# Delta rule levels of a hybrid decoder step: four heads in one copy and one subtraction, instead of two halves of two heads

**Profiler page.** How to read it: one execution, slowest core, us unless ns; L and a number is a source line. 1 busy time by engine, 2 the same in 40 slices (tenths; PEclk the granted TensorE clock), 3 DMA queues, 4 the chain that set the end, 5 groups by cost and what they waited for, 6 DMA issues and landing times. The chain is left out here.

```text
span 2607.3 us, 32747 instructions
## 1 busy us (share of the span) xinstructions
PE 2395.6 (92%) x12561; PEld 1449.0 (56%) x12561; DVE 745.8 (29%) x1524; ACT 487.2 (19%) x1331; POOL 461.5 (18%) x603
## 2 busy tenths in 40 slices
PE   8999998997879999699589999999499999999997
PEld 6446654886856656466466666544344444444443
DVE  2016342553556665344400000011411111111110
ACT  2101111332124555333100000010000000000000
POOL 1044121221311111200300000011112222222212
PEclk9999999998569999799789999999699999999999
DMA  5000300001300000465461000121579889889995
GB/s 171 33 32 33 128 12 1 2 2 38 66 1 2 1 2 1 121 180 158 126 178 33 2 31 33 51 92 62 216 271 317 315 314 314 315 317 321 317 318 160
DMA packets 185819, 331.66 MB, mean 127 GB/s; under 512 B 33989, under 2 KB 81614, under 8 KB 185486
## 3 DMA queue, kind: packets, MB, share of 16 engines
q1 hardware_dynamic: 161430, 293.38, 33.0%
q0 software_dynamic: 16096, 30.40, 4.2%
q10 hardware_dynamic: 8160, 6.07, 0.8%
HBM read 307.78 MB, written 51.37 MB: 138 GB/s over the span
## 5 line engine op out<-in xcount | busy, mean ns | idle before, releaser
L2535 PE MATMUL psum<-f_W,f_xT 128*128 128x512 f32 x1024 | 449.4, 597 | 6.1 <-DMA f_W<-w_up 4.6
L2535 PEld LDWEIGHTS psum<-f_W,f_xT 128*128 128x128 f32 x1024 | 192.8, 191 | 242.5 <-issue 231.7
L2044 PE MATMUL psum<-hT,x_wg 128*128 128x344 f32 x768 | 227.9, 455 | 4.4 <-DMA x_wg<-w_in 4.4
L2546 PE MATMUL psum<-f_W,f_aT 128*128 128x512 f32 x512 | 225.1, 593 | 1.1 <-DVE f_aT L2597 1.1
L379 PE MATMUL psum<-w,hT 128*128 128x512 f32 (+3 forms) x576 | 225.8, 550 | 0.0
L2044 PEld LDWEIGHTS psum<-hT,x_wg 128*128 128x128 f32 x768 | 146.8, 191 | 81.2 <-DMA x_wg<-w_in 4.5
L379 PE MATMUL psum<-hT,w 128*128 128x344 f32 x576 | 168.9, 454 | 0.0
L379 PEld LDWEIGHTS psum<-w,hT 128*128 128x128 f32 (+1 forms) x576 | 102.5, 181 | 114.3 <-issue 107.9
L2546 PEld LDWEIGHTS psum<-f_W,f_aT 128*128 128x128 f32 x512 | 94.8, 190 | 108.5 <-issue 107.1
L2586 DVE TENSOR_TENSOR f_a<-f_sg,psum 128x512 f32<-128x512 f32 x32 | 22.0, 687 | 443.7 <-ACT f_sg L2566 443.7
L1581 ACT ACTIVATE a_P<-psum,a_nmax 128x512 f32<-128x512 f32 (+4 forms) x256 | 122.8, 493 | 125.1 <-DVE a_nmax L1499 84.8
(11 more groups left out here) (506 smaller groups left out, 3241.7 us busy)
## 6 DMA issues: line engine op xcount, KB each, us to landing
f_W<-w_gate SPq DMA_DIRECT2D x32, 2048.0 KB, 14.8
f_W<-w_up SPq DMA_DIRECT2D x32, 2048.0 KB, 20.9
f_W<-w_down SPq DMA_DIRECT2D x32, 2048.0 KB, 9.6
k_stage<-cache_nsa SPq DMA_DIRECT2D x128, 192.0 KB, 2.5
w<-w_in SPq DMA_DIRECT2D x6, 2048.0 KB, 8.0
x_wg<-w_in SPq DMA_DIRECT2D x8, 1024.0 KB, 11.4
x<-x_prompt SPq DMA_DIRECT2D x8, 512.0 KB, 5.6
o_w<-w_out SPq DMA_DIRECT2D x2, 2048.0 KB
```

The lines of the kernel that those rows point to most:

```text
L2044: ins = nc.tensor.matmul(PS[b + i][:, 0:n], wg[q % 3][:, k, i, c:c + P], hT[:, k, t0:t0 + n], start=(k == 0), stop=(k == KD - 1))
L2535: ins = nc.tensor.matmul(PS[bank][:, :], xT[par][:, k, :], w[par][:, k, :], start=(k == 0), stop=(k == KD - 1))
L2546: ins = nc.tensor.matmul(PS[5 + half][:, :], aT[:, k, :], wd[par][:, k, 512 * half:512 * half + 512], start=(k == 0), stop=(k == 3))
```

**Starting point.**

| what | value |
|---|---|
| median of 3 runs | 2609.46 us (2608.59 to 2614.34) |
| the profiled execution | 2609.07 us, its span 2607.3 us |
| TensorE matmul busy | 2395.6 us, 92% of the span |
| VectorE busy | 745.8 us, 29% |
| ScalarE busy | 487.2 us, 19% |
| GpSimd busy | 461.5 us, 18% |
| from 475 to 625 us (150 us, chunks of the delta rule) | TensorE 136.88, VectorE 77.55, ScalarE 54.98, GpSimd 39.06 us busy; granted clock 1.00 of full speed |

**Reference program.**

```python
A = jnp.where(strict, jnp.einsum('bhncd,bhnsd->bhncs', kb, k) * dmask, 0.0) + jnp.eye(C, dtype=k.dtype)
u = lax.linalg.triangular_solve(A, v * beta[..., None], left_side=True, lower=True, unit_diagonal=True)
w = lax.linalg.triangular_solve(A, kb * jnp.exp(Gc)[..., None], left_side=True, lower=True, unit_diagonal=True)
...
def step(S, xs):
    u_c, w_c, qg_c, qk_c, kd_c, gl_c = xs
    v_new = u_c - jnp.einsum('bhcd,bhde->bhce', w_c, S)
    o_c = jnp.einsum('bhcd,bhde->bhce', qg_c, S) + jnp.einsum('bhcs,bhse->bhce', qk_c, v_new)
    S = S * jnp.exp(gl_c)[..., None, None] + jnp.einsum('bhcd,bhce->bhde', kd_c, v_new)
    return S, o_c
```

**Patch.** Each level has one product W of four heads, one copy of it, one product Z of four heads and one subtraction. W, and later X, lies in bank 4; Z, and later Y, in bank 6. Pairs of semaphores become single ones. X and Y are treated in the same way. The matmuls, their sizes and the work in the gaps are the same.

```diff
@@ -603,10 +603,10 @@
     with ctx:
         sem = L.signals.named("g_")
         gsum_done, gcol_ready, rows_tp, grow_done, kk_done, qk_done = map(sem, ("gsum", "gcol", "rows_tp", "grow", "kk", "qk"))
-        w_done, w_copied, z_done, tu_done = ([sem(f"{n}{i}") for i in range(2)] for n in ("w", "w_copied", "z", "tu"))
+        w_done, w_copied, z_done, tu_done = map(sem, ("w", "w_copied", "z", "tu"))
         mask_done, first_mask, t_init, u_init, low_ready, diag_ready, zeroed, s_scaled, vb_ready = map(
             sem, ("mask", "first_mask", "t_init", "u_init", "low", "diag", "zeroed", "s_scaled", "vb"))
-        x_done, x_copied, y_done, off_ready = ([sem(f"{n}{i}") for i in range(2)] for n in ("x", "x_copied", "y", "off"))
+        x_done, x_copied, y_done, off_ready = map(sem, ("x", "x_copied", "y", "off"))
         first_tp, wT_done, wT_copied, vnew_done, vnew_copied, o_done, qs_scaled, s_done, s_ready = map(
             sem, ("first_tp", "wT", "wT_copied", "vnew", "vnew_copied", "o", "qs_scaled", "s", "s_ready"))
         sums_done, d_in, d_exp, a_ready, qkd_ready, kv_ready, o_ready, dve_step, col_done, s_stored, small_ready = map(
@@ -637,7 +637,6 @@
         bc = lambda m: m.unsqueeze(1).to_broadcast(H4)
         bc64 = lambda m: m.unsqueeze(1).to_broadcast(C4)
         c4 = lambda ps: ps.rearrange("p (h n) -> p h n", h=DH)
-        bank = (PS[4], PS[6])
         col = lambda m: m.unsqueeze(2).to_broadcast(H4)
 
         @block.tensor
@@ -690,8 +689,7 @@
 
             def wT_product(c):
                 pe.wait_ge(zeroed, 2)
-                for half in range(2):
-                    pe.wait_ge(off_ready[half], c + 1)
+                pe.wait_ge(off_ready, c + 1)
                 pe.wait_ge(diag_ready, c + 1)
                 for h in heads:
                     ins = nc.tensor.matmul(PS[3][:, hs[h]], kbg[c % 2][:, h, :], U_of(c, h), start=True, stop=True)
@@ -743,43 +741,35 @@
             for c in range(NT):
                 for l in range(NL):
                     pe.wait_ge(mask_done, NL * c + l + 1)
-                    for half in range(2):
-                        if l:
-                            pe.wait_ge(tu_done[half], NL * c + l)
-                        else:
-                            pe.wait_ge(u_init, c + 1)
-                        for x in range(2):
-                            h = 2 * half + x
-                            for r in (up, dn):
-                                ins = nc.tensor.matmul(bank[half][r, 64 * x:64 * x + 64], B[l % 2][r, h, :], V_of(c, h, r), start=True, stop=True)
-                        ins.then_inc(w_done[half], 1)
+                    if l:
+                        pe.wait_ge(tu_done, NL * c + l)
+                    else:
+                        pe.wait_ge(u_init, c + 1)
+                    for h in heads:
+                        for r in (up, dn):
+                            ins = nc.tensor.matmul(PS[4][r, 64 * h:64 * h + 64], B[l % 2][r, h, :], V_of(c, h, r), start=True, stop=True)
+                    ins.then_inc(w_done, 1)
                     gap(c, (l, 0))
                     if l == 0:
                         pe.wait_ge(t_init, c + 1)
-                    for half in range(2):
-                        pe.wait_ge(w_copied[half], NL * c + l + 1)
-                        for x in range(2):
-                            h = 2 * half + x
-                            for r in (up, dn):
-                                nc.tensor.matmul(bank[half][r, 128 + 64 * x:192 + 64 * x], Wb[r, h, :], T_of(c, h, r), start=True, stop=True)
-                            for r in (up, dn):
-                                ins = nc.tensor.matmul(bank[half][r, 256 + 64 * x:320 + 64 * x], T_of(c, h, r), Wb[r, h, :], start=True, stop=True)
-                        ins.then_inc(z_done[half], 1)
+                    pe.wait_ge(w_copied, NL * c + l + 1)
+                    for h in heads:
+                        for r in (up, dn):
+                            nc.tensor.matmul(PS[6][r, 64 * h:64 * h + 64], Wb[r, h, :], T_of(c, h, r), start=True, stop=True)
+                        for r in (up, dn):
+                            ins = nc.tensor.matmul(PS[6][r, 256 + 64 * h:320 + 64 * h], T_of(c, h, r), Wb[r, h, :], start=True, stop=True)
+                    ins.then_inc(z_done, 1)
                     gap(c, (l, 1))
                 pe.wait_ge(low_ready, c + 1)
-                for half in range(2):
-                    pe.wait_ge(tu_done[half], NL * (c + 1))
-                    for x in range(2):
-                        h = 2 * half + x
-                        ins = nc.tensor.matmul(bank[half][up, 384 + 64 * x:448 + 64 * x], low[c % 2][dn, h, :], V_of(c, h, dn), start=True, stop=True)
-                    ins.then_inc(x_done[half], 1)
+                pe.wait_ge(tu_done, NL * (c + 1))
+                for h in heads:
+                    ins = nc.tensor.matmul(PS[4][up, 256 + 64 * h:320 + 64 * h], low[c % 2][dn, h, :], V_of(c, h, dn), start=True, stop=True)
+                ins.then_inc(x_done, 1)
                 gap(c, (NL, 0))
-                for half in range(2):
-                    pe.wait_ge(x_copied[half], c + 1)
-                    for x in range(2):
-                        h = 2 * half + x
-                        ins = nc.tensor.matmul(bank[half][up, 64 * x:64 * x + 64], T_of(c, h, up), X[up, h, :], start=True, stop=True)
-                    ins.then_inc(y_done[half], 1)
+                pe.wait_ge(x_copied, c + 1)
+                for h in heads:
+                    ins = nc.tensor.matmul(PS[6][up, 64 * h:64 * h + 64], T_of(c, h, up), X[up, h, :], start=True, stop=True)
+                ins.then_inc(y_done, 1)
                 gap(c, (NL, 1))
             for f in (wT_product, new_values, query_state, output_and_state):
                 f(NT - 1)
@@ -788,7 +778,7 @@
         def _(pool):
             def mask(c, l):
                 if NL * c + l >= 2:
-                    pool.wait_ge(w_done[1], NL * c + l - 1)
+                    pool.wait_ge(w_done, NL * c + l - 1)
                 nc.gpsimd.tensor_tensor(B[l % 2][:, :, :], bc64(C[f"level{LV[l]}"]), A[c % 2][:, :, :], ALU.mult).then_inc(mask_done, 1)
 
             def start(c):
@@ -799,7 +789,7 @@
                 nc.gpsimd.tensor_tensor(Bf[:, :, :], bc64(C["level1"]), A[c % 2][:, :, :], ALU.mult).then_inc(first_mask, 1)
                 pool.wait_ge(first_mask, c + 1)
                 if c >= 2:
-                    pool.wait_ge(y_done[1], c - 1)
+                    pool.wait_ge(y_done, c - 1)
                 nc.gpsimd.tensor_tensor(TU[c % 2][:, 0], bc64(C["ident64"]), Bf[:, :, :], ALU.subtract).then_inc(t_init, 1)
                 mask(c, 0)
                 mask(c, 1)
@@ -883,10 +873,8 @@
                 nc.vector.tensor_tensor(S[:, :, :], S[:, :, :], v4(PS[5]), ALU.add).then_inc(s_ready, 1)
 
             def off_diagonal(c):
-                for half in range(2):
-                    dve.wait_ge(y_done[half], c + 1)
-                    nc.vector.tensor_scalar(UF[c % 2][up, 2 * half:2 * half + 2, 64:P], bank[half][up, 0:128].rearrange("p (h n) -> p h n", h=2),
-                                            -1.0, None, ALU.mult).then_inc(off_ready[half], 1)
+                dve.wait_ge(y_done, c + 1)
+                nc.vector.tensor_scalar(UF[c % 2][up, :, 64:P], c4(PS[6][up, 0:256]), -1.0, None, ALU.mult).then_inc(off_ready, 1)
 
             sums(0)
             decays(0)
@@ -894,10 +882,9 @@
             first(0)
             for c in range(NT):
                 for l in range(NL):
-                    for half in range(2):
-                        dve.wait_ge(z_done[half], NL * c + l + 1)
-                        tu = TU[c % 2][:, :, 2 * half:2 * half + 2, :].rearrange("p i h n -> p i (h n)")
-                        nc.vector.tensor_tensor(tu, tu, bank[half][:, 128:384].rearrange("p (i n) -> p i n", i=2), ALU.subtract).then_inc(tu_done[half], 1)
+                    dve.wait_ge(z_done, NL * c + l + 1)
+                    tu = TU[c % 2][:, :, :, :].rearrange("p i h n -> p (i h n)")
+                    nc.vector.tensor_tensor(tu, tu, PS[6][:, :], ALU.subtract).then_inc(tu_done, 1)
                     if l == 0:
                         scaled_keys_and_values(c)
                     if l == 1:
@@ -950,13 +937,11 @@
                 ins.then_inc(qs_scaled, 1)
 
             def copy_x(c):
-                for half in range(2):
-                    act.wait_ge(x_done[half], c + 1)
-                    nc.scalar.copy(X[up, 2 * half:2 * half + 2, :], bank[half][up, 384:512].rearrange("p (h n) -> p h n", h=2)).then_inc(x_copied[half], 1)
+                act.wait_ge(x_done, c + 1)
+                nc.scalar.copy(X[up, :, :], c4(PS[4][up, 256:512])).then_inc(x_copied, 1)
 
             def diagonal(c):
-                for half in range(2):
-                    act.wait_ge(tu_done[half], NL * (c + 1))
+                act.wait_ge(tu_done, NL * (c + 1))
```

(5 more changed lines are left out.)

**Outcome.** The edit cost 0.85% of the run time.

The changed kernel takes 2631.99 us, median of 4 runs (2631.69 to 2637.23), against 2609.31 us (2608.59 to 2614.34) for the kernel before: 22.7 us more, a ratio of 1.0085 with a 95% interval of 1.0073 to 1.0098. It is slower, as forecast, but by half as much again as forecast, and 1 us above the range.

The account below looks back on a forecast made before the run. The handoff chain of TensorE, VectorE and ScalarE was taken to bound the kernel: 1.86 us a chunk, 15 us in 8 chunks, some 2 us for the end chunks, less slack: about 15 us, 2624.5 us, range 2617.5 to 2631.

Parts of the forecast that it names:

- the loss of the first and the last chunk: The stage's two end chunks, with empty gaps: some 2 us added, then let go against slack in TensorE's chain.
- the term behind gate rows: Gap of a level filled by the short product of gate rows: 0.2 us more per chunk.
- The mechanism: In each level, VectorE's subtraction under Z and ScalarE's copy under W lose their overlap: 0.74 us more where gaps are empty.
- The chain at a bare level: End of Z to next Z with no gap work: subtraction, W and copy in series, 1.96 us instead of 1.22.
- The full chunk: One chunk's levels plus X to Y: 0.74, 0.2, about 0.26 twice and 0.4, in all 1.86 us more.
- the wait for the decayed keys: Where TensorE already waits for VectorE's later work: VectorE ends 0.26 us later, counted about 0.26 us twice per chunk.
- from X to Y: After a chunk's levels: half the product and a longer copy, 0.4 us more per chunk.
- The strongest other way: Over 40 levels, VectorE's and ScalarE's queues bind, not latency: 8.4 and 6.4 us saved, near 2601 us; faster: chance 0.04.

**Why the direction was right and the size wrong.**

In each of the five levels of a chunk TensorE makes a product W, ScalarE copies it, TensorE makes Z from the copy, and VectorE subtracts Z; X and Y follow in the same manner. The main cause of the 22.7 us: the change gives up two overlaps in a chain of TensorE, VectorE and ScalarE in which each waits for the one before. With two halves VectorE subtracted heads 0 and 1 while TensorE made Z of heads 2 and 3, and W followed Z's end by 0.15 us; with one subtraction TensorE waits 0.88 us for it. Only making the two old subtractions wait for the whole of Z made the kernel 13.9 us slower, with nothing merged; merging the subtractions alone made it 13.5 us slower, merging the copies alone 8.8 us (its trace had a lower clock at the head of the stage). A full cycle of a chunk shows it with the clock at 1.00 in all: 23.27 us before, 23.83 with one copy, 24.77 with one subtraction, 25.32 with both, and 24.40 with the two late subtractions.

The forecast was 15 us. What failed is the sum: the loss of the first and the last chunk was put at some 2 us and then dropped as slack, the term behind gate rows was too small, and TensorE's clock stood in no term.

Point by point:

- **The mechanism** was forecast as it is. The prediction said that VectorE's start under Z and ScalarE's start under W would be lost, that a subtraction of 128x512 takes 0.68 us (it takes 0.687) and a copy of 128x256 0.37 us (0.372). The chain at a bare level was put at 1.96 us in place of 1.22, and measured 2.03. The 0.07 us lie in one handoff: the prediction gave 0.05 us from VectorE's end to W, and it took 0.14 (557.27 + 0.69 to 558.10); the trace before has 0.15 there (543.22 + 0.42, the mean of one subtraction, to 543.79).
- **The full chunk** was put at 1.86 us more and measured 2.05. The steps of a steady chunk, each the time between the starts of two products of TensorE, show where: Z to W at the two empty gaps +0.73 and +0.74, of which 0.47 is given back at once at the second, where TensorE had to wait for VectorE anyway; +0.27 at the wait for the decayed keys; +0.37 behind gate rows, where the prediction had 0.2; +0.34 from X to Y (0.4); +0.08 from W to Z. The term behind gate rows is the one that was too small: that product of 0.65 us doesn't cover VectorE's 0.69 and the two handoffs, and TensorE waits 0.30 us behind it.
- **The first and the last chunk** were the term that failed most. The prediction gave them "some 2 us" beyond a full chunk's loss and then let that go as slack. With the wait at the head filled, so that the clock stayed up there, the head with the first chunk lost 4.1 us and the last chunk with the tail 4.6 (0.9 of it a product at the lower clock), together 4.7 more than two full chunks. There the gaps that hide a handoff elsewhere are empty: in the first chunk there is no chunk before to work on, in the last none that follows. In the first chunk the step from Z to W grew by 0.73 or 0.74 us three times and by 0.38 once, and the step from W to Z by about 0.33 three times, where a full chunk has only 0.08 for that.
- **The clock** was left out. TensorE idles for 3.0 us at the head of the stage, and then the granted clock was 0.51 in the kernel before at 450 to 454 us and 1.00 from 458 us on; in the changed kernel it was 0.50 from 454 to 466 us and 1.00 from 470 us on. It is the lower of the two levels, 1.2 GHz in place of 2.4. With 11 products filled into that wait the clock was at 1.00 through the head of both kernels, and the loss of the stage fell from 24.1 to 21.1 us. So 3.0 us of the stage's loss in those executions is the clock at the head. That the filling is what kept it up is likely but not shown, as the kernel with only the subtractions merged kept it without filling. In the medians the clock's part isn't seen either: with the products filled in, the two kernels differ by 24.7 us, without them by 22.7.
- **The sum for the stage**, as the differences between these traces split it: 8 x 2.05 = 16.4 us for the chunks, 4.7 for the ends, 3.0 for the clock at the head, 24.1 us in all. The forecast had 15. The medians of the whole time differ by 22.7, those of the profiled executions by 28; how the rest arises stays open.
- **The strongest other way**, that the queues of VectorE and ScalarE bind and 0.21 us of VectorE's and 0.16 of ScalarE's time a level make the kernel faster, did not happen. The work did shrink, by 6.6 us on each engine over the kernel, but in the changed kernel VectorE had been idle before each of the 40 subtractions, for 99.8 us in total, and ScalarE before each of the 40 copies, for 102.1 us. In the kernel before it was 68.3 and 71.1 us, and only in about ten of the 40 levels did VectorE come to the subtraction straight from other work. So the time from a product's end to the next product's start counted, and not how much work lay in the two queues.

The Trainium skill, "Perfetto Trace Analysis", section "Optimizing Scalar/DVE Operations", says that grouping into larger operations helps an engine that is saturated, and that where ScalarE or VectorE aren't saturated but cause gaps on other engines, "breaking up instructions may allow work to be completed sooner". This case agrees, read backwards: VectorE was busy for 29% of the span before, and 52% of the full cycles (73.22 of 139.61 us), TensorE came to wait 0.88 us for it, and grouping the subtractions cost 1.50 us a chunk cycle. The Trainium skill, "Perfetto Trace Analysis", section "Matmuls", has independent groups of matmuls take turns in the PSUM banks, so that emptying one overlaps the next group. The run with two late subtractions puts a number on that overlap here: 1.13 us of 23.27.

**What to carry to other kernels.**

In a chain of handoffs like this one, a split in halves is worth what the first half's consumer hides under the second half's producer; the time that merging saves on the consuming engine did not come back here, since that engine's queue was not the limit. Look at what the consumer's wait ends on and at its idle time before you merge: 68 us idle in front of the subtractions of 40 levels said before the change that their number was not the problem. Count the first and the last turn of a pipelined loop by themselves, since there the gaps that hide handoffs are empty, and look at the granted clock wherever TensorE has just idled.

**What the runs showed of the hardware that was not expected.**

- Two subtractions of 128x256 back to back took 0.75 us, one of 128x512 0.69 us; the mean of a single 128x256 is 0.42 us. Splitting in two costs VectorE 0.06 us when both operands are there, not the 0.15 us that two times 0.42 against 0.69 suggests.
- The same 3.0 us wait of TensorE at the head was followed by the lower clock in the traces of the kernel before, of the changed kernel, of the merged copies and of the late subtractions, but not in that of the merged subtractions, which stayed at 1.00. With the wait filled it stayed up in both traces. How long the lower clock lasted differed (1.00 again in the piece from 458 us before, from 466 with the late subtractions, from 470 in the changed kernel, from 474 with the merged copies), and these five traces, one each, don't say what sets it.
- A stretch that neither kernel changes, in which the cache is read, took 252.0 us with the halves and 256.4 with the change, both with the wait filled. What sets this is open, and until it is known, a difference of 2 or 3 us in the whole time of this kernel says little about a change of 2 or 3 us in one stage.
